# Squares of the softmax keys: the shared rotary rows added by GpSimd instead of by a float32 matmul

**Profiler page.** How to read it: one execution, slowest core, us unless ns; L and a number is a source line. 1 busy time by engine, 2 the same in 40 slices (tenths; PEclk the granted TensorE clock), 3 DMA queues, 4 the chain that set the end, 5 groups by cost and what they waited for, 6 DMA issues and landing times.

```text
span 1244.2 us, 17723 instructions
## 1 busy us (share of the span) xinstructions
PE 1232.3 (99%) x5952; PEld 973.4 (78%) x5952; DVE 757.9 (61%) x1229; ACT 534.4 (43%) x869; POOL 232.9 (19%) x156
## 2 busy tenths in 40 slices
PE   8999999999999999999999999999999999999998
PEld 7767876788888888888886678757888888888887
DVE  6788978644544554544758899685445445445444
ACT  5675448644223224224437653595442242232331
POOL 1035430020120110210520544201202102002002
PEclk9999999999999999999999999999999999999999
DMA  6312220024223223223222222101223223222323
GB/s 232 102 51 68 73 81 2 23 97 132 87 99 100 96 91 101 101 84 101 101 87 84 68 68 85 52 2 51 85 101 102 85 102 101 89 97 100 100 96 108
DMA packets 30721, 108.37 MB, mean 87 GB/s; under 512 B 3536, under 2 KB 3536, under 8 KB 30672
## 3 DMA queue, kind: packets, MB, share of 16 engines
q1 hardware_dynamic: 29520, 103.82, 24.9%
q0 software_dynamic: 432, 2.86, 0.6%
q10 hardware_dynamic: 720, 1.07, 0.3%
HBM read 105.64 MB, written 2.10 MB: 87 GB/s over the span
## 4 chain that ended last, share of the span: by engine, by line
PE 92%; DVE 3%; ACT 3%; issue 1%; DMA 1%; ACTq 0%; DVEq 0%
PE bank L957 19%; PE bank L955 19%; PE bank L956 19%; PE bank L564 6%; PE bank L565 6%; PE bank L566 6%; PE bank L587 2%; PE bank L585 2%; PE bank L586 2%; PE bank L837 1%; PE bank L849 1%; PE bank L600 1%; PE bank L864 1%; PE bank L711 1%; PE bank L815 1%
## 5 line engine op out<-in xcount | busy, mean ns | idle before, releaser
L1010 ACT ACTIVATE wh<-raw 128x1024 fp32r<-128x1024 f32 x191 | 201.7, 1056 | 371.4 <-PE bank L957 246.5
L1341 DVE TENSOR_TENSOR wl<-raw,wh 128x1024 fp32r<-128x1024 f32 x161 | 248.0, 1540 | 76.9 <-ACT wh L1010 76.9
L955 PE MATMUL bank<-hh,wl 128*128 128x512 f32 x512 | 200.0, 391 | 0.0
L955 PE MATMUL bank<-xmh,wl 128*128 128x512 f32 x512 | 199.3, 389 | 0.0
L957 PE MATMUL bank<-hl,wh 128*128 128x512 f32 x512 | 199.2, 389 | 0.0
L957 PE MATMUL bank<-xml,wh 128*128 128x512 f32 x512 | 199.2, 389 | 0.0
L956 PE MATMUL bank<-xmh,wh 128*128 128x512 f32 x512 | 199.2, 389 | 0.0
L956 PE MATMUL bank<-hh,wh 128*128 128x512 f32 x512 | 199.2, 389 | 0.0
L529 POOL TENSOR_TENSOR x<-x,rsb 128x512 f32<-128x512 f32 x62 | 82.0, 1322 | 587.3 <-DVE rsb L1772 587.3
L1761 DVE TENSOR_TENSOR sqb<-tf 128x512 f32<-128x512 f32 x64 | 44.3, 692 | 180.9 <-ACT hh L1305 180.9
L564 PE MATMUL bank<-xgh,wl 128*128 128x512 f32 x368 | 151.6, 412 | 2.8 <-DVE xgl L1354 2.8
(11 more groups left out here) (231 smaller groups left out, 1677.2 us busy)
## 6 DMA issues: line engine op xcount, KB each, us to landing
raw<-in_stream SPq DMA_DIRECT2D x191, 512.0 KB, 3.3
out_y<-x SPq DMA_DIRECT2D x8, 256.0 KB, 3.8
x<-in_x ACTq DMA_DIRECT2D x4, 256.0 KB, 7.1
x<-in_x SPq DMA_DIRECT2D x4, 256.0 KB, 7.1
con<-in_consts POOLq DMA_DIRECT2D x1, 976.5 KB, 5.1
par<-in_params POOLq DMA_DIRECT2D x1, 916.0 KB, 5.2
par<-in_params POOLq DMA_DIRECT2D x1, 896.0 KB, 6.7
raw<-in_stream SPq DMA_DIRECT2D x2, 256.0 KB, 3.9
```

The lines of the kernel that those rows point to most:

```text
L955: pe.matmul(B.t[s][:], wl[:, s, n_block(k)], src_h[:, k], start=(k == 0), stop=False)
L1010: act.activation(wh[:, s], raw[:, s], ACT.Copy).then_inc(hi_ready.sem, 1)
L1341: vec.tensor_tensor(wl[:, s], raw[:, s], wh[:, s], ALU.subtract).then_inc(lo_ready.sem, 1)
```

**Old kernel.**

- median time, 3 runs: 1244.68 us (1244.66 to 1244.74)
- profiled execution, its time and span: 1245.98 us, 1244.2 us
- TensorE busy: 1232.3 us (99%)
- VectorE busy: 757.9 us (61%)
- ScalarE busy: 534.4 us (43%)
- GpSimd busy: 232.9 us (19%)
- chain that ended last: PE 92%, DVE 3%, ACT 3%

**Reference program.**

```python
kv_m = heads(rms_norm(m_ckv, mla_kv_latent_norm) @ mla_w_ukv, MLA_HEADS)
k_nope, v_m = kv_m[..., :MLA_NOPE_DIM], kv_m[..., MLA_NOPE_DIM:]
k_rope = jnp.broadcast_to(m_kr[:, :, None, :], (B, S, MLA_HEADS, MLA_ROPE_DIM))
k_m = rms_norm(jnp.concatenate([k_nope, k_rope], axis=-1), mla_k_norm)
```

**Patch.** The squares of the 32 rotary rows go into `krq`, a plane of zeros, twice: at rows 0 to 31 and at rows 64 to 95, so once for each head of a pair. For each pair ScalarE squares the keys, GpSimd adds the plane, ScalarE rounds the sum, VectorE takes the rest, and TensorE sums with two float32r matmuls. The float32 matmul with `turn_rows` goes, with its constant. The plane lies where `gvt` lies later, and GpSimd clears it at the head of each layer.

```diff
-        gvt, _ = place("gvt", [P, TB, GLA_H * GLA_DV])
+        gvt, gvt0 = place("gvt", [P, TB, GLA_H * GLA_DV])
+        krq, _ = place("krq", [P, T], at=gvt0)
...
-                pool.memset(cqn[QK:P, 1], 0.0).then_inc(padded.sem, 1)
+                pool.memset(cqn[64:P, 1], 0.0).then_inc(padded.sem, 1)
                 pool.wait_ge(*padded.at(l, 1))
+                alone(pool)
+                pool.memset(krq[:], 0.0).then_inc(padded.sem, 1)
+                pool.wait_ge(*padded.at(l, 2))
...
+                    if u in (13, 14):
+                        i = norm_index(f"mkst{u - 13}")
+                        pool.wait_ge(*krsq_ready.at(l, 1))
+                        pool.wait_ge(*ksq_ready.at(l, u - 13))
+                        pool.tensor_tensor(sqb[:, i % 2], sqb[:, i % 2], krq[:], ALU.add).then_inc(ksq_summed.sem, 1)
                     if u in (14, 15):
                         key_end(u - 14)
...
-                    pe.wait_ge(*krsq_ready.at(l, 0))
                     pe.wait_ge(*B.vacant(l, name))
-                    pe.matmul(B[name][:], turn_rows[:], cqn[:, 1], start=True, stop=False)
                     pe.wait_ge(*nsl_ready.at(l, i - FIRST_PART))
-                    pe.matmul(B[name][:], blk_r[:], sqh[:, i % 2], start=False, stop=False)
+                    pe.matmul(B[name][:], blk_r[:], sqh[:, i % 2], start=True, stop=False)
                     pe.matmul(B[name][:], blk_r[:], sql[:, i % 2], start=False, stop=True)\
                         .then_inc(*B.on_fill(name))
...
+                def key_square(pr):
+                    i = norm_index(f"mkst{pr}")
+                    act.wait_ge(*B.filled(l, f"mk{pr}"))
+                    act.activation(sqb[:, i % 2], B[f"mk{pr}"][:], ACT.Square).then_inc(ksq_ready.sem, 1)
+                    act.wait_ge(*ksq_summed.at(l, pr))
+                    act.activation(sqh[:, i % 2], sqb[:, i % 2], ACT.Copy).then_inc(nsq_ready.sem, 1)
...
-                        act.activation(cqn[64:QK, 1], kT[64:QK, 0], ACT.Square).then_inc(krsq_ready.sem, 1)
+                        act.wait_ge(*padded.at(l, 2))
+                        act.activation(krq[0:ROPE], kT[64:QK, 0], ACT.Square).then_inc(krsq_ready.sem, 1)
+                        act.activation(krq[64:QK], kT[64:QK, 0], ACT.Square).then_inc(krsq_ready.sem, 1)
...
-                        square_high("mkst0", B["mk0"][:], wait=B.filled(l, "mk0"))
+                        key_square(0)
                     if u == 14:
-                        square_high("mkst1", B["mk1"][:], wait=B.filled(l, "mk1"))
+                        key_square(1)
```

More of the change, by code:

```diff
@@ L207 @@
 FIRST_PART, N_PARTS = 7, 5
-ACT_LINKS = 2 + N_PARTS
+ACT_LINKS = 2 + N_PARTS - 2
 def build_trunk(nc, x_in, stream, params, consts, out):
@@ L282, in build_trunk @@
         blk_r, _ = place("blk_r", [P, P], F32R)
-        turn_rows, _ = place("turn_rows", [P, P])
         rcol, _ = place("rcol", [P, TB])
@@ L346, in build_trunk @@
         rows_ready = S("rows_ready", 0)
-        padded = S("padded", 2)
+        padded = S("padded", 3)
+        ksq_ready = S("ksq_ready", 2)
+        ksq_summed = S("ksq_summed", 2)
         cq_summed = S("cq_summed")
@@ L360, in build_trunk @@
         nrs_used = S("nrs_used", N_NORM, start=2)
-        krsq_ready = S("krsq_ready")
+        krsq_ready = S("krsq_ready", 2)
         krg_ready = S("krg_ready")
@@ L736, in _ @@
                 pe.wait_ge(*B.vacant(l, "cqst"))
-                pe.wait_ge(*rows_ready.at(0, 3))
+                pe.wait_ge(*rows_ready.at(0, 0))
                 pe.matmul(B["cqst"][:], ones[:], sqb[:, 0], start=True, stop=True).then_inc(*B.on_fill("cqst"))
@@ L1332, in _ @@
                 vec.sem_inc(freed, 1)
-            vec.memset(turn_rows[0:64], 0.0).then_inc(rows_ready.sem, 1)
-            vec.memset(turn_rows[64:QK], 1.0).then_inc(rows_ready.sem, 1)
-            vec.memset(turn_rows[QK:P], 0.0).then_inc(rows_ready.sem, 1)
             vec.memset(ones_r[:].bitcast(F32), 1.0).then_inc(rows_ready.sem, 1)
```

**Effect.** New time over old: 1.0065, so slower.

The changed kernel takes 1251.96 us (median; 1251.88 to 1255.30 in 4 runs) against 1244.68 us. The ratio of the means is 1.0065, with a 95% interval of 1.0049 to 1.0081: slower. The one run of 1255.30 us lifts it; by the medians the loss is 7.3 us, a ratio of 1.0058.

What follows compares the result with a forecast made beforehand. TensorE was taken as the bound. Its 3.5 us gain from four fewer float32 matmuls was outweighed by late banks, each layer losing about 1.25 us, 2.5 us in all: 1247.2 us, range 1244.4 to 1249.4 us.

Steps and rivals of the forecast that it cites:

- The chain up to the first bank: Second pair: GpSimd's low part, then its 1.32 us addition, make ScalarE's rounding 2.1 us late; first bank free about 125.7 us.
- the wait of TensorE for both banks: At the value products: TensorE, 1.74 us ahead, waits for both key-product banks; each layer loses about 1.25 us.
- both scalings slip by 2.1 us: VectorE's scalings of both pairs, behind ScalarE's factors, each end 2.1 us later; banks free at about 125.7 and 133.1 us.
- The gain at the first pair: TensorE at the first pair's sum: two float32r matmuls shrink it from 1.33 to 0.46 us, giving back 0.87 us.
- the first pair's addition fits into its slack: GpSimd's addition for the first pair, behind a whole unit, was claimed to fit without delay; no size given.

Runs made afterwards that it cites:

- the doubling: Changed kernel, but GpSimd doubles the rotary plane instead of adding it to the squares, and ScalarE does not wait for it: 1243.75 us, ratio 0.9991.

**Why the prediction was wrong.**

The prediction was 1247.2 us, 2.5 us more than before; the changed kernel took 1251.96 us, 7.3 us more.

**The main cause.** It takes 7.3 us more mainly because VectorE frees the PSUM banks of the two key products too late for the value products that reuse them: TensorE waits 7.5 us in four waits, two in each layer, that the kernel before does not have. Two things make it late, both behind the second pair's addition. GpSimd adds only after the low part of a unit's weights (what is left of them beside the rounded high part), and ScalarE, and VectorE behind it, wait for the sum. And so VectorE's scaling falls into GpSimd's next low part, where a product of two SBUF operands took 2.60 us in place of 0.68 us. With that low part held back until VectorE was through, the kernel took 1248.4 us: 3.6 us less. With nobody waiting for the additions, which leaves the rotary rows out of the sum, it took 1243.75 us: 4.7 us less again. With the matmul put back for the second pair alone it took 1245.5 us.

**The chain up to the first bank: right.** The prediction had ScalarE's rounding wait for GpSimd's low part and the addition of 1.32 us, late by 2.1 us. The addition took 1.31 us, and the rounding started 2.0 us late, the earlier start of the profiled execution taken off. It had the first value product start at 125.7 us; that was 124.67 us in a trace that runs 1.0 us early for a reason at its very start. It also named the wait of TensorE for both banks.

**The step that failed: "both scalings slip by 2.1 us".** The first did. The second slipped by 3.9 us, since the price of VectorE's work was carried over from its old place in time. In the new place GpSimd was running. With the low part cut to half, VectorE's product shrank from 2.60 to 1.52 us, by as much as GpSimd's instruction did, and the kernel took 1250.04 us. The missed term is 1.9 us a layer, 3.8 us in all, which would have made the predicted loss 6.3 us; the run without that overlap gave back 3.6 us. The Trainium skill has this rule, on the page "SBUF — State Buffer": by the section "Who interferes with whom" a VectorE instruction with two inputs from SBUF contends with a GpSimd instruction that reads SBUF, and by the section "SBUF: two separate sides" whoever starts first holds the shared ports for its whole instruction. The runs agree: 1.27 us and 2.37 us of GpSimd made 1.52 us and 2.60 us of VectorE. The trace of before had a case of it, too: a 32x512 addition of two SBUF operands that began at 94.02 us, inside GpSimd's low part of 92.45 to 94.81 us, took 1.34 us instead of 0.68 us. And one stood in the very chain that the prediction moved, VectorE's low part of the second pair's squares, which took 1.46 us instead of 0.69 us:

```profile
120.21 1.06 POOL L488 TENSOR_TENSOR tf<-kinv,e 128x512 f32<-128x512 f32 x1
```

```profile
120.36 1.46 DVE L1431 TENSOR_TENSOR sql<-sqb,sqh 128x512 fp32r<-128x512 f32 x1
```

**The gain at the first pair: sized too large, by the same effect.** The prediction gave back 0.87 us a pair, and held that the first pair's addition fits into its slack. The second pair's sum did shorten by 0.88 us when nobody waited for the addition, but the first pair's by 0.45 us only, and in the changed kernel by 0.20 us (1.35 us from the last matmul of the unit to the next product, for 1.55 us). GpSimd's addition held up a VectorE operation with two SBUF operands, 1.42 us in place of 0.68 us. So VectorE's low part of the squares, which had ended 0.07 us ahead of the start of the unit's last matmul, ended 0.66 us behind it, and TensorE waited. In the second layer it had ended 0.30 us behind it and now ended 0.66 us behind it; there a part of the gain was out of reach anyway. No run took this addition alone away; that it is the cause rests on the traces, in which a GpSimd instruction 0.25 us shorter made both the VectorE operation and TensorE's gap 0.25 us shorter. The time hardly suffered: TensorE stood waiting for the first value product's bank in any case, and the chain that sets this bank free starts with ScalarE's split of weights at 115.72 us, ahead of the first pair's sum at 116.11 us.

**A small term left out.** ScalarE now squares the rotary rows twice, 0.63 us more, ahead of a split of weights for the token units. VectorE's low part of those weights then ends at 36.94 us, and TensorE, which took a matmul of this unit every 0.13 us, has a gap of 0.30 us before the next unit:

```profile
36.69 0.29 PE L597 MATMUL bank<-wl,xgh 128*128 128x280 f32 x1
36.99 0.39 PE L595 MATMUL bank<-wh,xgl 128*128 128x280 f32 x1
```

With the 0.1 us that the next gap is longer, it is 0.28 us a layer.

**The sum again.** A layer of the changed kernel: -0.20 us at the first pair, +0.34 us up to the first value product (1.90 us from the last matmul of the unit ahead, for 1.56 us), +2.97 us from there to the second (9.30 for 6.33 us), +0.28 us at the token units: 3.4 us, 6.8 us in two layers, of 7.3 us measured. The last 0.5 us are spread over the rest in steps of 0.1 to 0.2 us, and I did not trace them.

**What to carry to other kernels.**

Before work goes to an idle engine, look at what stands ahead of it in that engine's order and who will wait behind it: at the second pair 1.31 us of GpSimd's work made ScalarE 2.0 us late in each layer. When a chain slips, work out anew what each operation of it will run beside: in the stretches looked at here, a VectorE operation with two SBUF operands took longer by what was left of the GpSimd instruction that it met, less 0.13 or 0.14 us. That holds for operations outside the chain too, if the chain stands behind them in an engine's order. And a matmul taken off TensorE gives back only what the next thing it needs lets it run ahead, here 0.20 of 0.88 us at the first pair.

**What the runs showed of the hardware.**

VectorE operations with two SBUF operands and GpSimd's instructions held each other up for whole instructions, not in proportion; the one that started second waited. Mostly that was VectorE. In one run it was GpSimd: with nobody waiting for the additions, its product `tf` began at 120.17 us, while VectorE's low part of the squares (119.30 to 120.77 us, itself late by the doubling) was under way, and took 1.52 us, where it took 1.05 to 1.08 us elsewhere.

```profile
120.17 1.52 POOL L493 TENSOR_TENSOR tf<-kinv,e 128x512 f32<-128x512 f32 x1
```

```profile
119.30 1.47 DVE L1446 TENSOR_TENSOR sql<-sqb,sqh 128x512 fp32r<-128x512 f32 x1
```

In the rows looked at here, operations with one such SBUF operand kept their time. In the changed kernel the scaling with one operand in PSUM and one in SBUF (besides a column of gains) began at 133.16 us, inside a low part of GpSimd, and took its usual 0.76 us; the product of two SBUF operands right behind it took 1.37 us instead of 0.68 us:

```profile
132.43 2.35 POOL L505 TENSOR_TENSOR wl<-raw,wh 128x1024 fp32r<-128x1024 f32 x1 [2.72 <-ACT wh L1017]
```

```profile
133.95 1.37 DVE L1478 TENSOR_TENSOR kT<-kT 32x512 f32<-32x512 f32 x1
```

So did selection steps beside other low parts: a replacement of 128x512 that began at 93.31 us, inside the low part of 92.45 to 94.81 us in the kernel before, took 0.67 us.
